# Gated attention: the gate projected as column units inside the heads, heads normalised one by one, third weight tile ahead of X

## The chip, the cores and the metric

The kernel runs on the 8 cores of one Trainium2 chip. Every core computes the first block (gated linear attention, a feed-forward, softmax attention, a second feed-forward) over all 512 tokens; in the second block each core keeps 64 tokens of its own. The metric is the device time of the slowest core in microseconds.

## What is computed

The change lies in the first mixer, `gla_mixer`. With D = 1024, S = 512, 4 heads, key width 128 and value width 256 per head, and chunks of 64 tokens:

```python
proj = h @ w_in                       # q 512, k 512, v 1024, g 1024, r 2*16 columns
la = log_sigmoid(r_dir @ w_up + b_up) / 16          # per head and direction
b = cumsum(la) within a chunk; q_dec = q*exp(b); k_inv = k*exp(-b)
att = where(mask, q_dec @ k_inv.T, 0)               # within a chunk
kv_chunk = (k * exp(b_end - b)).T @ v               # one per chunk
state = exp(b_end)[..., None] * state + kv_chunk    # scan over the 8 chunks
o = att @ v + q_dec @ state_before                  # both directions are added
o = rmsnorm(o, norm_w) * silu(g)                    # per head
x = x + o @ w_out
```

## The kernel before

All weights come as one stream of 128x1024 tiles ("units") through a ring of three buffers: SyncE (SP) loads `w_raw`, ScalarE (ACT) copies it to a rounded `w_hi` (`act_feed`, L389), VectorE (DVE) subtracts to `w_lo` (`dve_feed`, L397), and TensorE (PE) forms hi*hi + hi*lo + lo*hi, 24 matmuls of 128x512 per unit. A buffer is refilled once PE is done with the unit in it. `pe_t_unit` (L419) makes a transposed result, 128 output columns by 512 tokens, in one bank from one unit; `pe_n_pass` (L497) makes 512 output columns for the four token tiles in banks 4 to 7 from four units.

At the start ACT loads x transposed (`x_T`, three transfers) on its own DMA queue, SP loads two weight tiles, waits for the last part of `x_T`, loads X, and goes on with the weights. ACT forms `hT_hi`, DVE `hT_lo`; then ACT squares the four tiles of X (L2308) for the row norms.

The gated attention (`gla_pe`, `gla_act`, `gla_dve`) is written out by hand and has four stages:

- Columns: nine `pe_t_unit`s, q of heads 0 to 3, k of heads 0 to 3, then r. DVE scales each result (L1048, L1052).
- Rows: for each head h the logits of its decays (L842), then a `pe_n_pass` (v, v, g, g). Beside the pass ACT and DVE make the decays of head h: ACT absolute value, exp, ln (L948 to L953), DVE the chunked scan (`cumulate`, L1001 to L1010), ACT four exps (L958 to L962), DVE the operands `qd`, `ki`, `ke` (L1017 to L1020).
- Heads: for each head PE makes scores (L882), the chunks' key-value products (L890, from `keN`, the turned keys), turns the keys of the next head (L871), and makes the outputs (within the chunk L900, from the state L909). DVE masks the scores (L1076), scans the state (`gla_state`, 14 steps of 128x256, L1090 and L1092), copies the keys (L1069) and the outputs (L1108) out of the banks. PE's outputs wait until the scan of the head is through.
- End: the squares of a head are ACT's (L983), the norm and the gate DVE's (L1037): heads 0 to 2 together, head 3 by itself. Then PE transposes the outputs (`pe_transposes`, L591), ACT and DVE split them (L601, L609), and a `pe_n_pass` of two times four units multiplies by `w_out`; it ends in the border to the feed-forward (L449, L463).

Buffers of a stage overlay those of others: `hE_hi` and `hE_lo` lie where q and k of the gated attention are.

Of the kernel before, what the change touches and what calls it, by code (L numbers as in the profile page):

```python
# [22 lines left out]
P = 128  # L23
# [144 lines left out]
def build(nc, T, out):  # L168
    ctx = ExitStack()
    with ctx:  # L170
# [9 lines left out]
        gla_at = ExitStack()  # L180
        St = sb("gla_state", [P, 2, 8, GLA_DV], F32, gla_at)
        keN = sb("gla_keN", [P, 2, S], F32, gla_at)
        gla_at.close()
# [27 lines left out]
        def overlay(*tensors):  # L211
# [12 lines left out]
            ("gla_mask", [P, 2, P], U32), ("gla_gate_up", [P, S]), ("gla_rstd_row", [P, S]))  # L224
        dch = stat[:, 80:144].rearrange("p (b d c) -> p b d c", b=GLA_H, d=2)
# [214 lines left out]
        TO_FFN = Border(True, (2, 3, 4, 5))  # L440
        TO_ATTENTION = Border(False, (0, 1, 2, 3))
# [27 lines left out]
        def pe_n_pass(pe, at, hi, lo, K, nbs, toks=TT, need=None, turn=None):  # L469
# [4 lines left out]
            for nb in range(nbs):  # L474
                k = 0
                group = 0
                while k < K:
# [13 lines left out]
                    for t in range(toks):  # L491
                        if k == 0 and at.njob + nb * toks + t >= toks:
                            pe.wait_ge(n_free, at.njob + nb * toks + t - toks + 1)
                        for kk, part in halves:
                            w0 = part * 512
                            for i, (h, w) in enumerate(((hi, w_hi), (hi, w_lo), (lo, w_hi))):
                                mm = nc.tensor.matmul(PS[4 + t][:, :], h[:, kk, t * P:(t + 1) * P],  # L497
                                                      w[:, s, w0:w0 + 512],
                                                      start=(kk == 0 and i == 0), stop=(kk == K - 1 and i == 2))
# [3 lines left out]
                        elif halves[-1][0] == K - 1:  # L503
                            mm.then_inc(n_ready, 1)
                        if turning and halves[-1][0] == K - 1 and t:
                            pe_turn_late(pe, at, t - 1, at.njob + nb * toks + t, turn)
# [327 lines left out]

        def gla_pe(pe, at):


            def logits(h):
                for d in range(2):
                    if h:  # L840
                        pe.wait_ge(lg_free, 2 * h + d - 1)
                    nc.tensor.matmul(PS[d][:, :], wup[32 * d:32 * d + 16, h * P:(h + 1) * P], r1[32 * d:32 * d + 16, d, :],  # L842
# [23 lines left out]
            def turn_keys(h):  # L866
                for d in range(2):
# [4 lines left out]
                    mm.then_inc(gl_bank, 1)  # L872

            turn_keys(0)
            keys_free = 0
            for h in range(GLA_H):
# [26 lines left out]
                def carried(b, t):  # L903
                    o = slice((t % 2) * 256, (t % 2) * 256 + 256)
                    for c in (2 * t, 2 * t + 1):
                        rows_ = slice((c % 2) * 64, (c % 2) * 64 + 64)
                        ds_ = [d for d in range(2) if (c > 0, c < 7)[d]]
                        for d in ds_:
                            mm = nc.tensor.matmul(b[rows_, o], qd[:, sl, d, c * 64:(c + 1) * 64], St[:, d, c, :],  # L909
# [23 lines left out]
        def gla_act(a, ch, at):  # L933
# [3 lines left out]
            skip_t(at, 9)  # L937
            act_feed(a, at, at.unit + RING)
            at.ring = 2

            def decays(h):

                sl = h
# [3 lines left out]
                for d in range(2):  # L947
                    last = nc.scalar.activation(bb[:, d, :], PS[d][:, :], ACT.Abs, bias=PR(("gla_b_f", "gla_b_b")[d], h))  # L948
# [3 lines left out]
                for d in range(2):  # L952
                    nc.scalar.activation(bb[:, d, :], bb[:, d, :], ACT.Ln, bias=1.0).then_inc(gl_soft, 1)  # L953
                for d in range(2):
                    n = 2 * h + d
                    act_feed(a, at, at.unit + 1 + d + RING)
                    a.wait_ge(gl_scan, n + 1)
                    nc.scalar.activation(qd[:, sl, d, :], bb[:, d, :], ACT.Exp, scale=1.0 / 16)  # L958
                    nc.scalar.activation(ki[:, sl, d, :], bb[:, d, :], ACT.Exp, scale=-1.0 / 16)
                    nc.scalar.activation(dch[:, sl, d, :], bb[:, d, (63, 0)[d]::64], ACT.Exp, scale=1.0 / 16)  # L960
                    a.wait_ge(gl_diff, n + 1)
                    nc.scalar.activation(ke[:, sl, d, :], ke[:, sl, d, :], ACT.Exp, scale=1.0 / 16).then_inc(gl_exp, 1)  # L962

            def projected(nbs, first):

                for nb, t in n_results(a, at, KD, nbs, act_feed):
                    nb += first
                    dst = (v1 if nb < 2 else g1)[:, t, (nb % 2) * 512:(nb % 2) * 512 + 512]
                    nc.scalar.activation(dst, PS[4 + t][:, :], ACT.Copy, scale=stat[:, 12 + t:13 + t]).then_inc(n_free, 1)

            for h in range(GLA_H):
                decays(h)
                projected(1, h)
            a.wait_ge(n_free, at.njob)
            for t in range(TT):
                nc.scalar.activation(g1[:, t, :], g1[:, t, :], ACT.Silu)
            for h in range(GLA_H):
                if h == GLA_H - 1:
                    a.wait_ge(gl_ms, 1)
                    nc.scalar.activation(stat[:, 48:60], stat[:, 32:44], ACT.Sqrt).then_inc(gl_sd, 1)  # L980
# [5 lines left out]
            a.wait_ge(gl_ms, 2)  # L986
# [1524 lines left out]
```

## Time and profile before

| | |
|---|---|
| median of 3 runs | 1723.43 us (1722.88 to 1725.05) |
| profiled execution, its own time | 1735.56 us |
| its span on the slowest core (core 6) | 1733.7 us |
| PE, DVE, ACT busy on core 6 | 1543.8, 918.9, 593.7 us |

The span goes from a core's first to its last instruction. The execution profiled was some 12 us longer than the median of the runs; times within it are read against its own.

### The profile page before, as it was taken

What the parts mean: (1) busy time and instruction counts of PE and PEld (TensorE: products, weight loads), DVE (VectorE), ACT (ScalarE), POOL (GpSimd) and SP (SyncE); (2) the same over time, 40 slices, a digit from 0 to 9 for tenths busy, and PEclk for the clock granted to TensorE, in tenths of its full rate; (3) what the DMA queues carried; (4) which work ended last, traced back from release to release, by engine and by line L of the source; (5) the groups of instructions that cost most, each with busy time, mean ns of one, the idle gap of its engine ahead of it and who ended that gap; (6) DMA issues with size and microseconds to landing.
All of it is one profiled execution on the core that took longest, in us unless ns stands there. A gap on an engine that the chain in (4) does not pass through costs nothing.

```text
span 1733.7 us, 17293 instructions; the slowest of 8 cores (1696.8 to 1733.7 us)
## 1 busy us (share of the span) xinstructions
PE 1543.8 (89%) x6807; PEld 1149.4 (66%) x6807; DVE 918.9 (53%) x1470; ACT 593.7 (34%) x918; POOL 232.6 (13%) x175
## 2 busy tenths in 40 slices
PE   6999889999999999989999999999999997824454
PEld 5777668888888888855688888888866864501111
DVE  3466654666347743586357743775334431476443
ACT  4476023434224433456344422443333421201000
POOL 0000000000000000050000000000235310177760
PEclk9999998889999999989999999999999899966667
DMA  6323002222333332210135333223242149699996
GB/s 220 98 85 97 1 17 71 85 86 85 98 97 91 93 108 84 86 49 1 51 107 158 97 98 97 88 95 109 74 134 88 62 152 334 208 322 336 327 328 222
DMA packets 60417, 218.48 MB, mean 126 GB/s; under 512 B 7120, under 2 KB 8016, under 8 KB 59952
## 3 DMA queue, kind: packets, MB, share of 16 engines
q1 hardware_dynamic: 39024, 143.67, 26.2%
q0 software_dynamic: 18432, 67.12, 11.7%
q10 hardware_dynamic: 2880, 6.59, 1.3%
q8 instruction: 54, 0.88, 0.2%
q14 instruction: 27, 0.22, 0.0%
HBM read 216.96 MB, written 0.26 MB: 125 GB/s over the span
## 4 chain that ended last, share of the span: by engine, by line
PE 78%; DVE 9%; DMA 8%; ACT 2%; issue 2%; POOL 1%; another core or an unknown queue 0%; ACTq 0%; DVEq 0%; POOLq 0%
PE bank L419 34%; PE bank L497 30%; DMA hT_lo_spent<-in_peer_v,ro_experts 3%; PE bank L1219 2%; DMA expert_rows_a<-in_peer_u,ro_experts 1%; DMA tail_ring<-in_tail_weights 1%; DVE gla_state L1092 1%; PE bank L1495 1%; PE bank L1330 1%; PE bank L909 1%; PE bank L900 1%; DVE w_lo L397 1%; PE bank L2037 1%; DMA x_T<-in_weights 1%; DMA X<-in_x 1%
## 5 line engine op out<-in xcount | busy, mean ns | idle before, releaser
L397 DVE TENSOR_TENSOR w_lo<-w_raw,w_hi 128x1024 fp32r<-128x1024 f32 x185 | 228.5, 1235 | 252.1 <-ACT w_hi L389 251.8
L389 ACT ACTIVATE w_hi<-w_raw 128x1024 fp32r<-128x1024 f32 x185 | 194.9, 1054 | 292.5 <-PE bank L497 261.7
L419 PE MATMUL bank<-hT_hi,w_hi 128*128 128x512 f32 x496 | 198.9, 401 | 3.8 <-DVE w_lo L397 3.8
L419 PE MATMUL bank<-hT_lo,w_hi 128*128 128x512 f32 x496 | 198.1, 399 | 0.0
L419 PE MATMUL bank<-hT_hi,w_lo 128*128 128x512 f32 x496 | 198.0, 399 | 0.0
L497 PE MATMUL bank<-w_hi,hT_hi 128*128 128x512 f32 x416 | 167.1, 402 | 1.4 <-DVE hT_lo L1268 1.4
L497 PE MATMUL bank<-w_lo,hT_hi 128*128 128x512 f32 x416 | 165.0, 397 | 0.0
L497 PE MATMUL bank<-w_hi,hT_lo 128*128 128x512 f32 x416 | 164.9, 396 | 0.0
L419 PE MATMUL bank<-hE_hi,w_hi 128*128 128x512 f32 x352 | 141.9, 403 | 0.0
L419 PE MATMUL bank<-hE_hi,w_lo 128*128 128x512 f32 x352 | 141.8, 403 | 0.0
L419 PE MATMUL bank<-hE_lo,w_hi 128*128 128x512 f32 x352 | 141.4, 402 | 0.0
L497 PE MATMUL bank<-w_hi,act_hi 128*128 128x512 f32 x352 | 138.1, 392 | 1.4 <-DVE X L690 0.7
L497 PE MATMUL bank<-w_hi,act_lo 128*128 128x512 f32 x352 | 137.1, 389 | 0.0
L497 PE MATMUL bank<-w_lo,act_hi 128*128 128x512 f32 x352 | 137.0, 389 | 0.0
L419 PEld LDWEIGHTS bank<-hT_hi,w_hi 128*128 128x128 f32 x496 | 96.5, 195 | 27.6 <-DVE w_lo L397 4.7
L419 PEld LDWEIGHTS bank<-hT_lo,w_hi 128*128 128x128 f32 x496 | 96.4, 194 | 20.4
L419 PEld LDWEIGHTS bank<-hT_hi,w_lo 128*128 128x128 f32 x496 | 96.2, 194 | 20.5
L2265 POOL TENSOR_TENSOR w_hi<-w_raw,zero 128x1024 fp32r<-128x1024 f32 x17 | 32.4, 1904 | 549.8 <-PE bank L497 509.4
L1293 POOL TENSOR_TENSOR at_qn<-at_qkv,at_rstd 128x2048 f32<-128x2048 f32 x1 | 3.6, 3601 | 751.9 <-DVE at_rstd L1416 751.9
L577 DVE TENSOR_TENSOR bank<-bank,own_gate 128x512 f32<-128x512 f32 x93 | 64.8, 696 | 62.3 <-PE bank L419 58.2
L497 PEld LDWEIGHTS bank<-w_hi,hT_hi 128*128 128x128 f32 x416 | 80.1, 192 | 21.4 <-issue 3.3
L497 PEld LDWEIGHTS bank<-w_hi,hT_lo 128*128 128x128 f32 x416 | 80.2, 193 | 16.9
(417 smaller groups left out, 2434.2 us busy)
## 6 DMA issues: line engine op xcount, KB each, us to landing
w_raw<-in_weights SPq DMA_DIRECT2D x202, 512.0 KB, 3.5
tail_ring<-in_tail_weights SPq DMA_DIRECT2D x25, 512.0 KB, 8.3
hT_hi_spent<-in_tail_weights SPq DMA_DIRECT2D x11, 512.0 KB, 12.4
w_raw<-in_tail_weights SPq DMA_DIRECT2D x9, 512.0 KB, 7.5
w_spent<-in_tail_weights SPq DMA_DIRECT2D x9, 512.0 KB, 8.9
hT_lo_spent<-in_tail_weights SPq DMA_DIRECT2D x8, 512.0 KB, 17.7
w_lo_spent<-in_tail_weights SPq DMA_DIRECT2D x6, 512.0 KB, 10.6
X<-in_x SPq DMA_DIRECT2D x1, 2048.0 KB, 9.7
```

The lines of the kernel that those rows point to most:

```text
L389: nc.scalar.activation(w_hi[:, s, :], w_raw[:, s, :], ACT.Copy).then_inc(w_hi_done, 1)
L397: nc.vector.tensor_tensor(w_lo[:, s, :], w_raw[:, s, :], w_hi[:, s, :].bitcast(F32), ALU.subtract).then_inc(w_split, 1)
L419: mm = nc.tensor.matmul(bank[:, :], w[:, s, k * P:(k + 1) * P], h, start=(k == 0 and i == 0), stop=(k == KD - 1 and i == 2))
L497: mm = nc.tensor.matmul(PS[4 + t][:, :], h[:, kk, t * P:(t + 1) * P], w[:, s, w0:w0 + 512], start=(kk == 0 and i == 0), stop=(kk == K - 1 ...
L577: nc.vector.tensor_tensor(b[:, :], b[:, :], rB[:, :], ALU.mult).then_inc(t_scaled, 1)
L900: nc.tensor.matmul(b[:, (t % 2) * 256:(t % 2) * 256 + 256], att[:, d, t * P:(t + 1) * P], v1[:, t, h * 256:(h + 1) * 256], start=(d == 0), ...
L909: mm = nc.tensor.matmul(b[rows_, o], qd[:, sl, d, c * 64:(c + 1) * 64], St[:, d, c, :], start=False, stop=(d == ds_[-1]))
L1092: ins = nc.vector.scalar_tensor_tensor(out=St[:, d, to, :], in0=St[:, d, c, :], scalar=dch[:, h, d, c:c + 1], in1=kv, op0=ALU.mult, op1=AL ...
L1219: mm = nc.tensor.matmul(PS[4 + h % 2][:, :], value(kk, h), pTbuf[:, h % 2, kk, :], start=(kk == 0), stop=(kk == KT - 1))
L1330: return nc.tensor.matmul(bank[:, :], qT[:, h, t * P:(t + 1) * P], kT[:, h // (AT_H // AT_KV), :], start=True, stop=True)
L1495: mm = nc.tensor.matmul(halves(bank)[e], lhs(k), w[:, e * 512:e * 512 + 512], start=(k == 0), stop=(k == KD - 1))
L2265: nc.gpsimd.tensor_tensor(w_hi[:, s, :], w_raw[:, s, :], zeros, ALU.add).then_inc(w_hi_done, 1)
```

## The change

The gate's 1024 columns become eight column units in transposed layout, two in each head: one between the key-value products of the two directions, one before the outputs. The unit order becomes r, q0, k0, q1, k1, ..., v, gate, `w_out`. The logits of heads 0 and 1 are made after the fourth column unit, in banks of their own, and the decays of heads 0 and 1 move into the column stage; only two row passes (v) are left. Outputs are normalised without the gate (`tensor_scalar`), heads 0 and 1, then 2, then 3; PE transposes them in `turn_out`, DVE multiplies bank, gain and gate (`product`), ACT and DVE split the product (`high`, `low`) into `hE` for blocks 0 to 3 and `hT` for 4 to 7. Blocks 0 and 1 are turned within head 3, block 2 before the product with `w_out`, blocks 3 to 7 in its first half. The state and `keN` lie in places of q, k, b and r that are spent. SP loads a third weight tile ahead of X, and ACT splits it ahead of the squares.

```diff
         def gla_pe(pe, at):
...
+                if i == 3:
+                    pe.wait_ge(t_free, 1)
+                    logits(0)
+                    logits(1)
+            pe.wait_ge(t_free, 7)
+            logits(2)
+            at.ring = 2
+            pe.wait_ge(lg_free, 2)
+            pe_n_pass(pe, at, hT_hi, hT_lo, KD, 1, between=lambda group, t: pe.wait_ge(lg_free, 4) if (group, t) == (0, 1) else None)
             pe.wait_ge(t_free, at.tjob)
-            at.ring = 2
-            for h in range(GLA_H):
-                logits(h)
-                pe_n_pass(pe, at, hT_hi, hT_lo, KD, 1)
+            logits(3)
+            pe_n_pass(pe, at, hT_hi, hT_lo, KD, 1)
...
+            def turn_out(k):
+
+                pe.wait_ge(gl_norm, (1, 1, 2, 3)[k // 2])
+                pe.wait_ge(t_free, at.tjob - 1)
...
+                    if d == 0:
+                        pe_t_unit(pe, at)
                 if h + 1 < GLA_H:
                     keys_free = job[0]
                     turn_keys(h + 1)
+                pe_t_unit(pe, at)
+                if h + 1 == GLA_H:
+                    turn_out(0)
+                    turn_out(1)
...
             pe.wait_ge(gl_free, GJ * GLA_H)
-            pe.wait_ge(gl_norm, 1)
-            pe_transposes(pe, at, v1, ks=range(KD - 2))
-            pe.wait_ge(gl_norm, 2)
-            pe_transposes(pe, at, v1, ks=range(KD - 2, KD))
-            pe_n_pass(pe, at, hT_hi, hT_lo, KD, 2, turn=TO_FFN)
+            turn_out(2)
+            at.tr += KD
+            at.fresh = True
+            pe_n_pass(pe, at, hT_hi, hT_lo, KD, 2, turn=GLA_TO_FFN, early=True,
+                      between=lambda group, t: turn_out(O_TURNS[group, t]) if (group, t) in O_TURNS else None)
...
+            def gate(j):
...
+                act_feed(a, at, at.unit + RING)
+                a.wait_ge(t_free, at.tjob)
+                nc.scalar.activation(gT[:, j, :], gT[:, j, :], ACT.Silu)
...
+            def high(k):
...
+                a.wait_ge(t_free, at.tjob)
+                nc.scalar.activation(h_of(k, True)[0], gT[:, k, :], ACT.Copy).then_inc(tr_hi, 1)
...
+            high(0)
+            high(1)
+            squares(GLA_H - 1)
+            roots((3,), 3)
+            for k in range(2, KD):
+                high(k)
...
+            def product(k):
...
+                nc.vector.scalar_tensor_tensor(out=gT[:, k, :], in0=PS[at.tjob % 2][:, :], scalar=PR("gla_norm", k), in1=gT[:, k, :],
+                                               op0=ALU.mult, op1=ALU.mult).then_inc(t_free, 1)
...
+            def low(k):
...
+                nc.vector.tensor_tensor(lo, gT[:, k, :], hi.bitcast(F32), ALU.subtract).then_inc(tr_free, 1)
...
+                    if d == 0:
+                        if h == 3:
+                            normalise((2,), 2)
+                        gated(2 * h)
...
+            for k in range(2, KD):
+                product(k)
+                if k == 2:
+                    mean_squares((3,))
+                if k == 3:
+                    normalise((3,), 3)
+                low(k)
...
-                if u == 1:
+                if u == 2:
                     sp.wait_ge(xt_in[2], 16)
                     sp.dma_start(X[:, :, :], T["x"]).then_inc(x_in, 16)
...
-            act_feed(a, at, 2)
+            act_feed(a, at, RING)
             a.wait_ge(x_in, 16)
             for t in range(TT):
-                if t == 2:
-                    act_feed(a, at, RING)
```

On PE, head 0 of the attention before (scores, key-value products, keys of the next head, first outputs):

```order
L882 MATMUL bank<-gla_qd,gla_ki 128x128 x8
L890 MATMUL bank<-gla_v,gla_keN 128x256 x14
L871 MATMUL bank<-cst,gla_ke 128x128 x8
L900 MATMUL bank<-gla_v,gla_att 128x256 x4
L909 MATMUL bank<-gla_state,gla_qd 64x256 x3
```

The same place of the changed kernel, where L423 is the column unit (24 matmuls, of which the first stands here), L917 and L888 the key-value products and the turned keys:

```order
L909 MATMUL bank<-gla_qd,gla_ki 128x128 x8
L917 MATMUL bank<-gla_v,gla_r 128x256 x7
L423 MATMUL bank<-hT_hi,w_hi 128x512
...
L917 MATMUL bank<-gla_v,gla_r 128x256 x7
L888 MATMUL bank<-cst,gla_ke 128x128 x8
L423 MATMUL bank<-hT_hi,w_hi 128x512
...
L933 MATMUL bank<-gla_v,gla_att 128x256 x4
```

The products are cut in two by a unit, and a second unit stands between the keys and the outputs.

On DVE in the column stage the results and the low parts of the weights stood alone before:

```order
L1048 TENSOR_TENSOR gla_q<-bank,gla_rstd_row 128x512
L397 TENSOR_TENSOR w_lo<-w_raw,w_hi 128x1024
L1048 TENSOR_TENSOR gla_k<-bank,gla_rstd_row 128x512
```

In the changed kernel (L1120 a result, L401 a low part, L1073 to L1082 the scan of head 0, L1089 to L1092 its operands) the same stage has:

```order
L401 TENSOR_TENSOR w_lo<-w_raw,w_hi 128x1024
L1073 TENSOR_SCALAR gla_la<-bank,par 128x512
L1076 TENSOR_TENSOR gla_la<-gla_la,gla_b 128x512
L1078 SCALAR_TENSOR_TENSOR gla_b<-cst,gla_la 128x512
L1082 TENSOR_TENSOR gla_ke<-gla_b 128x512
L1120 TENSOR_TENSOR gla_k<-bank,gla_rstd_row 128x512
...
L1089 SCALAR_TENSOR_TENSOR gla_qd<-gla_q,gla_qd 128x512
L1091 TENSOR_TENSOR gla_ki<-gla_k,gla_ki 128x512
L1092 TENSOR_TENSOR gla_ke<-gla_k,gla_ke 128x512
```

Four scans and four sets of operands now stand among the results and the low parts that PE waits for.

On ACT, at the start, before (L389 a weight tile, L2308 the squares of X, L641 the root):

```order
L389 ACTIVATE w_hi<-w_raw 128x1024
L2308 ACTIVATE gla_g,stat<-X 128x1024 x2
L389 ACTIVATE w_hi<-w_raw 128x1024
L2308 ACTIVATE gla_g,stat<-X 128x1024 x2
L641 ACTIVATE stat<-stat 128x4
L389 ACTIVATE w_hi<-w_raw 128x1024 x3
```

And changed:

```order
L393 ACTIVATE w_hi<-w_raw 128x1024 x2
L2436 ACTIVATE gla_g,stat<-X 128x1024 x4
L649 ACTIVATE stat<-stat 128x4
L393 ACTIVATE w_hi<-w_raw 128x1024 x3
```

The third tile's split no longer stands behind the wait for X.

## Rows read from the trace of the kernel before

**Rows 1.** The page's chain that ended last, by engine.

```profile
PE 78%; DVE 9%; DMA 8%; ACT 2%; issue 2%; POOL 1%; another core or an unknown queue 0%; ACTq 0%; DVEq 0%; POOLq 0%
```

**Rows 2.** Span and mean granted clock of the slowest core.

```profile
core 6: 1733.7 us, clock 0.929
```

**Rows 3.** Waits of PE, core 6, 0 to 420 us: total, times, longest.

```profile
PE bank L419 <- DVE w_lo L397: 3.8, 2, 3.6
PE bank L900 <- DVE gla_state L1092: 3.6, 4, 1.0
PE bank L591 <- DVE hT_lo L609: 2.8, 1, 2.8
PE bank L890 <- DVE gla_state L1092: 2.2, 4, 0.8
PE bank L871 <- DVE gla_state L1092: 1.7, 3, 0.6
PE bank L909 <- DVE gla_state L1092: 1.6, 1, 1.6
PE bank L842 <- DVE gla_r L1052: 1.5, 1, 1.5
```

**Rows 4.** Stretches, core 6: length; busy PE, PEld, DVE, ACT, POOL; clock; DMA.

```profile
29.20:71.40 42.20, 40.73 (x176) 33.42 (x176) 17.60 (x22) 10.78 (x13) 0.00 (x0) 0.96 0.35 113
71.40:165.30 93.90, 93.82 (x400) 74.11 (x400) 59.89 (x72) 64.88 (x92) 0.00 (x0) 0.98 0.29 90
182.40:199.40 17.00, 14.95 (x97) 10.66 (x97) 10.74 (x20) 1.71 (x8) 0.00 (x0) 1.00 0.00 0
218.40:244.20 25.80, 19.52 (x122) 15.02 (x122) 21.26 (x45) 9.38 (x26) 0.00 (x0) 0.93 0.00 1
```

**Rows 5.** Chain that ended last, core 6: start, length, what.

```profile
37.26 32.69 PE bank L419 x144
...
72.53 23.58 PE bank L497 x96
...
120.20 21.98 PE bank L497 x96
...
235.98 1.72 ACT gla_ki L983 x8
```

**Rows 6.** Start, core 6, by time: ACT's first square, third weight tile; DVE's fourth tile.

```profile
24.76 1.06 ACT L2308 ACTIVATE gla_g<-X 128x1024 f32<-128x1024 f32 x1 [6.25 <-DMA X<-in_x]
...
26.85 1.04 ACT L389 ACTIVATE w_hi<-w_raw 128x1024 fp32r<-128x1024 f32 x1
...
31.73 1.22 DVE L397 TENSOR_TENSOR w_lo<-w_raw,w_hi 128x1024 fp32r<-128x1024 f32 x1
```

**Rows 7.** DMA queues, core 6, 4 to 8 us: packets, MB, share.

```profile
q10 hardware_dynamic: 177, 0.53, 45.3%
q1 hardware_dynamic: 163, 0.57, 43.1%
```

**Rows 8.** DVE by line, core 6, 165.3 to 240 us: busy, mean ns, idle before.

```profile
L1092 DVE SCALAR_TENSOR_TENSOR gla_state<-gla_state,stat,bank 128x256 f32<-128x256 f32 x48 | 23.1, 480 | 2.8
...
L1108 DVE COPY gla_v<-bank 128x512 f32<-128x512 f32 x8 | 5.5, 690 | 14.3 <-PE bank L909 14.3
```

**Rows 9.** Head 3's end, core 6, by time: ACT's table load, PE's transposes.

```profile
221.02 1.28 ACT L980 ACT_TABLE_LOAD   x1
...
236.00 1.97 PE L591 MATMUL bank<-cst,gla_v 128*128 128x128 f32 x16 [0.80 <-DVE gla_v L1108]
240.77 3.47 PE L591 MATMUL bank<-cst,gla_v 128*128 128x128 f32 x16 [2.80 <-DVE hT_lo L609]
```

**Rows 10.** Stretches with clock, the first for core 0, the others core 6.

```profile
250.60:411.70 161.10, 160.31 (x718) 131.22 (x717) 101.63 (x130) 68.74 (x97) 0.00 (x0) 1.00 0.29 92
...
73.20:76.60 3.40, 3.40 (x9) 2.66 (x9) 0.00 (x0) 3.35 (x5) 0.00 (x0) 0.50 0.42 154
250.60:411.70 161.10, 160.83 (x632) 133.78 (x632) 87.89 (x111) 59.53 (x86) 0.00 (x0) 0.81 0.25 79
```

More of the change, by code:

```diff
@@ L224, in build, with state @@
             ("gla_mask", [P, 2, P], U32), ("gla_gate_up", [P, S]), ("gla_rstd_row", [P, S]))
+        keN = r1
+        state_places = [x[:, e * GLA_DV:(e + 1) * GLA_DV] for x in (q1[:, 2, :], q1[:, 3, :], k1[:, 2, :], k1[:, 3, :], la[:, :], bb[:, 0, :], bb[:, 1, :])
+                        for e in range(2)]
+        def state(d, c):
+            return state_places[7 * d + c - (1, 0)[d]]
+        gT = g1[:, :, :].rearrange("p t (a x) -> p (t a) x", x=S)
         dch = stat[:, 80:144].rearrange("p (b d c) -> p b d c", b=GLA_H, d=2)
@@ L467, in pe_turn_late, with pe_n_pass @@
                 at.tr += KD - EARLY
-        def pe_n_pass(pe, at, hi, lo, K, nbs, toks=TT, need=None, turn=None):
+        def pe_n_pass(pe, at, hi, lo, K, nbs, toks=TT, need=None, turn=None, early=False, between=None):
             base = at.unit
@@ L504, in pe_n_pass @@
                             mm.then_inc(n_ready, 1)
+                        if between and nb == 0:
+                            between(group, t)
                         if turning and halves[-1][0] == K - 1 and t:
@@ L936, in gla_act, with softplus @@
             act_rstd_row(a, gla_rB, 7, 1)
[L937 to L943, printed above, removed]
+            act_feed(a, at, at.unit + 4 + RING)
+            def softplus(h):
                 a.wait_ge(lg_bank, 2 * h + 2)
@@ L947, in decays @@
                 for d in range(2):
-                    last = nc.scalar.activation(bb[:, d, :], PS[d][:, :], ACT.Abs, bias=PR(("gla_b_f", "gla_b_b")[d], h))
+                    last = nc.scalar.activation(bb[:, d, :], PS[LOGIT_BANKS[h][d]][:, :], ACT.Abs, bias=PR(("gla_b_f", "gla_b_b")[d], h))
                 ch.link(last)
@@ L985, in gla_act @@
                 last.then_inc(gl_ss, 1)
-            a.wait_ge(gl_ms, 2)
-            nc.scalar.activation(stat[:, 60:64], stat[:, 44:48], ACT.Sqrt).then_inc(gl_sd, 1)
-            act_transposed(a, at, lambda k: PR("gla_norm", k))
+            def high(k):
+                at.tjob += 1
+                a.wait_ge(t_free, at.tjob)
+                nc.scalar.activation(h_of(k, True)[0], gT[:, k, :], ACT.Copy).then_inc(tr_hi, 1)
+                at.tr += 1
+            for h in range(GLA_H):
+                if h == 2:
+                    roots((0, 1), 1)
+                if h == 3:
+                    roots((2,), 2)
+                gate(2 * h)
+                gate(2 * h + 1)
+                if h + 1 < GLA_H:
+                    squares(h)
+            high(0)
[4 more added lines that the diff above has]
+                high(k)
+                if k == KD - 2:
+                    act_feed(a, at, at.unit + 1 + RING)
             ffn_load(a, 0)
-            act_border(a, ch, at, KD, lambda k: PR("norm_ffn", k), TO_FFN)
+            act_border(a, ch, at, KD, lambda k: PR("norm_ffn", k), GLA_TO_FFN)
         def gla_dve(v, ch, at):
@@ L1053, in gla_dve @@
             last.then_inc(t_free, 1)
+            fed(2)
+            projected(q1[:, 0, :])
+            fed(3)
+            projected(k1[:, 0, :])
+            projected(q1[:, 1, :])
+            fed(4)
+            cumulate(0, 0)
+            projected(k1[:, 1, :])
+            fed(5)
+            cumulate(0, 1)
+            projected(q1[:, 2, :])
+            fed(6)
+            operands(0, 0)
+            operands(0, 1)
+            projected(k1[:, 2, :])
+            fed(7)
+            projected(q1[:, 3, :])
+            cumulate(1, 0)
+            fed(8)
+            cumulate(1, 1)
+            projected(k1[:, 3, :])
+            operands(1, 0)
+            operands(1, 1)
             dve_feed(v, at, at.unit + RING)
             at.ring = 2
-            for h in range(GLA_H):
+            for h in range(2, GLA_H):
                 for d in range(2):
@@ L1103, in gla_dve @@
                     job += 2
-                else:
-                    normalise(range(GLA_H - 1), 1)
+                if h == 2:
+                    normalise((0, 1), 1)
+                gated(2 * h + 1)
+                if h == 3:
+                    product(0)
+                    product(1)
+                    low(0)
+                    low(1)
                 for j in range(2):
```

113 lines of the change are left out of this document (66 added, 47 removed).

## The prediction, made before the changed kernel ran

> **What bounds the kernel now.** I read the chain that ended last first. It lies on PE for 78% [rows 1], so a change gains where PE waits or has its lower clock, and PE's own work costs what it costs. Next the spans: core 6 is the slowest, with a mean granted clock of 0.929 [rows 2]; that is a matter of its own, taken up below. Then PE's waits up to 420 us: seven kinds with 17.2 us together [rows 3]. The reader is to see three places in them. One is 3.6 us on a weight tile's low part at the start. One is 1.5 us on `gla_r` ahead of the logits. The rest, 11.9 us, lies in the heads and behind them: waits for the state's scan (3.6, 2.2, 1.7, 1.6) and for the split of the transposed outputs (2.8); the wait for the last head's output adds 0.8 [rows 9]. The stretch of a whole head shows it again: 17.00 us long, PE busy for 14.95, DVE for 10.74 [rows 4]. Neither is full; they take turns. In the rows stage PE is busy for 93.82 of 93.90 us [rows 4], so the eight gate units done there have nothing to hide and cost their full price, while they would fit into the waits of the heads.
>
> **PE's work stays the same.** Eight gate units leave as two row passes, 2 x 21.98 = 43.96 us, and come back as eight column units: 144 matmuls in 32.69 us are six units, so 5.45 us each, 43.6 us [rows 5]. Four logits and eight blocks of transposes are as many as before. So the sum is one of waits. It is made against the profiled execution (span 1733.7, time 1735.56) and then taken to the median of the runs, 1723.43.
>
> **Start.** ACT's split of the third tile stands behind the wait for X, which ended at 24.76, and behind two squares: 26.85 [rows 6]. Now it stands ahead, so unit 2 follows unit 1 without the wait of 3.6 us. What is late next is unit 3: its low part ended at 31.73 + 1.22 = 32.95 [rows 6], behind squares, root and the memset. One 1.04 us tile leaves the squares, so 31.9. Against that, the third tile's 0.5 MB now goes ahead of X and beside `x_T`, on which unit 0 and X's issue wait. From 4 to 8 us the two queues have 45.3% and 43.1% of the DMA engines and together 1.10 MB in 4 us [rows 7]; at that rate 0.5 MB is 1.8 us, of which I charge 1.6 to `x_T` and to X (bounds: 0 if the tile finds idle engines, 1.8 if all of it goes ahead). PE had unit 2 behind it, and the norm's small matmuls, at 37.26 - 0.25 = 37.0 [rows 5]. It now does units 1 and 2 back to back, 2 x 5.45, and would start unit 3 at about 33.2; its tile is there at 31.9 + 1.6 = 33.5. Gain 3.4 us (2 to 5).
> The Trainium skill ("DMA: Bandwidth & Descriptors", Queues, rings and completion order) has each DMA engine go round between the queues with work, packet by packet. By that rule, the trace agrees (45.3% and 43.1%), the tile on SP's queue slows `x_T` and does not merely follow it.
>
> **Columns and rows.** The logits of heads 0 and 1 no longer wait for r, which is the first unit: 1.5 us [rows 3]. Core 6 then had a granted clock of 0.50 from 73.2 to 76.6 [rows 10], the level of 1.2 GHz, and its first pass took 23.58 instead of 21.98 [rows 5]: 1.6 us more. With no wait ahead of it I count that back too. Against it stands a denser DVE. Over the rows stage DVE was busy 59.89 us, of which 16 low parts of 1.22 are 19.5; the other 40.4 are 10.1 per head [rows 4, 6]. Two heads, 20.2 us, join the 17.60 us of the column stage: 37.8 of 42.2 [rows 4]. PE has a ring of three tiles there, two units or 10.9 us of slack, and DVE waits in order for ACT's ln and exps. Going through the queue with these durations, the low parts come 0.8 to 5 us ahead of the unit that needs them; the tightest are the third and the fourth unit of the first v pass (0.8 and 1.0 us). I allow 0.4 us of stalls. Gain 1.5 + 1.6 - 0.4 = 2.7 us (bounds: -3, if DVE falls behind by a scan and operands more than I think, to 3.1).
>
> **Heads 0 to 2.** In a head PE now has 14.95 us of old work [rows 4] and two units, 25.85 together. DVE has 10.74, two gate results of about 0.69 like a 128x512 copy [rows 8] and two low parts of 1.22: 14.6. It also waits for each gate unit in its order, so I went through one head from its scores: scores and four products to 4.0, unit to 9.4, products and keys to 12.5, unit to 17.95, outputs to 26.0. DVE scans the first direction by 6.8, takes the gate result at 9.5, the low part by 11.8, scans the second by 15.5, turns the keys by 16.8. The outputs ask for both scans at about 19.9, after their first four matmuls: no wait is left. The scan's waits per head (2.05 us: 17.00 - 14.95) go, 6.15 in three heads: gain 6.2 us. Even if the scan of a direction came 3 us later it would stay hidden.
>
> **Head 3 and the end.** The stretch 218.4 to 244.2 has PE busy for 19.52 of 25.80 [rows 4]: 6.3 us of waits. The last 16 transposes took 3.47 where the first took 1.97 [rows 9]; 1.5 more. Together 7.8 us could go. What stays or is new: turn 1 waits for the last gate result, 0.3; turn 2 waits for the last output's copy, 0.8 as now; and block 3. Its low part stands behind the last head's squares, a table load of 1.28 [rows 9], root, mean, reciprocal and four scalings on ACT and DVE. Counted from the last copy: squares 1.72 [rows 5], load and root to 3.3, block 2 to 4.6, block 3's product 5.3, normalising (four at 0.40; an instruction of this form is not in the trace, bounds 0.2 and 0.48 [rows 8]) to 7.1, low part 7.8. PE's first group takes 5.45 and three turns of 0.5 and asks at 7.0: 0.8 us. Blocks 4 to 7 need a product, ACT's half and a low part each, about 2.1 us in turn, while PE spends 2.9 us per block: hidden, unless DVE is late by more than 1 us. Gain 7.8 - 1.9 = 5.9 us (4 to 7).
> The Trainium skill ("ScalarE: Activation LUTs", What ACT_TABLE_LOAD costs) gives a switch of table sets 1283 ns and another 1380 ns of drain. The row shows 1.28 us, and I go by it; with the drain block 3 would come 1.4 us later and the sum be 16.8. Three of the four more table loads lie in heads in which ACT is busy 1.71 of 17 us [rows 4].
>
> **Sum.** 3.4 + 2.7 + 6.2 + 5.9 = 18.2 us: the profiled execution would be 1717.4 and the median 1705.2; I say 1705. Everything behind is PE's chain again and moves up as it is; the border's blocks 0 to 3 only change places (`hT` for `hE`), at no cost, as both are spent by then.
>
> **Rivals.**
> *DVE in the column stage is the bound.* For it: 37.8 of 42.2 us, in order, with waits for ACT between. Against: ten us of slack. If it falls behind, PE waits for two or three low parts, 2 to 3 us each; gain 10 to 13, 1710 to 1713. Chance 0.15.
> *The units don't fill the waits.* PE could wait in the heads at other places: a gate unit holds up DVE, which holds the scan. For it: DVE takes gate and low part before the second scan. Against: 3 us of room. It would leave start and rows alone: 1723.4 - 6.1 = 1717. Chance 0.07.
> *More clock comes back.* Core 6 lost 1.6 us to its spell of 0.50. Another one or two and no charge for `x_T`: 1697 to 1700. Chance 0.05.
> *The clock falls instead: slower.* From 250.6 to 411.7 core 6 had 0.81 and 632 matmuls, core 0 1.00 and 718 [rows 10]: 12.0% or 19.3 us lost. The changed kernel runs PE without a gap from the start to the feed-forward. If that brings this clock on the slowest core of every execution where it was not, and from the heads on (85 us more, 10.2 us), the time is 1705 + 29.5 = 1734.5. It decides against the change from 18.2 / 0.120 = 152 us of such clock. Against: core 0 did the same dense work beside it with 1.00. Shorter stretches end in between. Chance 0.09: 0.06 slower, 0.02 the same, 0.01 faster by a little.
> The Trainium skill ("TensorE: Matmul & The Clock Gate", Seeing it yourself) has a current limiter that takes a whole die to 13/16 once three cores run dense matmuls, and holds it while the load lasts. By that rule this rival is the rule and not the exception; the trace shows 0.81 on core 6 for 161 us and not on core 0, so it bears this out in part only.
>
> **Numbers.** The forecast, 1700 to 1709, has 0.64. The range 1699 to 1714 adds the DVE rival (0.15) and a part of the third (0.03); outside lie the rest of it, the unfilled waits and the clock, 0.18. A change under 0.2% (3.4 us) can't be told from none in this kernel. Faster: 0.64 + 0.15 + 0.07 + 0.05 + 0.01 = 0.92; same 0.02; slower 0.06.
>
> **What would show it.** PE's waits from 25 to 37 us gone (a stall under 1.5 us ahead of unit 3); `x_T` about 1.6 us later; no wait ahead of the logits; heads 0 to 2 at 25.9 us each with no wait on the state; the last head's product with `w_out` with one stall of about 0.8 us at its second group; the feed-forward some 18 us earlier than now. It would be wrong if PE waits on low parts in the column stage, if the outputs wait for the scan, or if the slowest core's granted clock falls.

## The result, and the profile after

The changed kernel took 1702.37 us (median of 4 runs, 1699.07 to 1705.8), the kernel before 1723.43 (three runs, 1722.88 to 1725.05; a fourth one, at 1786.6 us, counts as slow and is left out, as slow ones are from all ratios here). That is 21.1 us between the medians; the ratio is 0.9869, 95% interval 0.9849 to 0.9888. The prediction was 1705 (1699 to 1714). The profiled execution took 1700.24 us. Its cores, as the list of spans has them (the slowest is now core 3, and core 6 of [rows 2] is the first to end):

```profile
core 3: 1698.4 us, clock 0.940
...
core 6: 1683.9 us, clock 0.946
```

PE's waits from 0 to 420 us on core 3, where [rows 3] had seven kinds (total, times, longest). The very first wait, for the first weight tile, is in neither list: 9.2 us before on core 6, 10.8 now on core 3.

```profile
PE bank L423 <- DVE hT_lo L2455: 1.8, 2, 1.6
PE bank L423 <- DVE w_lo L401: 1.0, 2, 0.8
PE bank L888 <- issue: 0.8, 1, 0.8
PE bank L897 <- DVE gla_v L1231: 0.8, 1, 0.8
PE bank L468 <- DVE X L698: 0.8, 2, 0.4
PE bank L897 <- DVE gla_g L1120: 0.5, 1, 0.5
```

No wait on the state's scan, none on the split of the outputs, none ahead of the logits. What stays stands at the start (`hT_lo`, `w_lo`), at the last copy (0.8) and at turn 1 (`gla_g`, 0.5). Stretches of core 3: the rows stage, one head, the last head (columns as in [rows 4]):

```profile
71.50:116.00 44.50, 44.50 (x193) 35.11 (x192) 36.10 (x45) 33.50 (x51) 0.00 (x0) 0.99 0.32 95
148.09:173.88 25.79, 25.79 (x145) 19.56 (x145) 14.50 (x24) 4.87 (x12) 0.00 (x0) 1.00 0.13 41
199.68:227.00 27.32, 26.06 (x144) 19.46 (x144) 17.95 (x33) 9.02 (x17) 0.00 (x0) 1.00 0.13 39
```

A head lasts 25.79 us with PE busy throughout and DVE for 14.50; the prediction had 25.9 and 14.6. Next, where the gain lies. The table gives medians over the eight cores, read from PE's instructions: the first scores of head 0, the first scores of head 3, and the first turned block of X at each border.

| us | before | after | after, second chip |
|---|---|---|---|
| start to scores of head 0 | 167.7 | 119.8 | 117.2 |
| heads 0 to 2 | 51.5 | 77.3 | 77.3 |
| head 3 and product, to the border | 53.0 | 58.3 | 58.3 |
| border to border, first feed-forward | 359.0 | 355.4 | 355.3 |
| border to border, attention | 215.9 | 215.9 | 215.9 |
| border to border, second feed-forward | 359.0 | 359.9 | 359.0 |

With two row passes (44.0) out of the first line, six gate units (32.7) in the second and two (10.9) in the third, the first three lines give 3.9 (6.5 on the second chip), 6.9 and 5.6 us. The first line is the least sure: its single cores run from 164.2 to 169.5 us before and from 117.1 to 123.8 after. The fourth line gives 3.6 us that no step of the prediction has. (The 359.9 in the last line is the middle between cores 0 to 3, with 361 us and a short stretch at a lower clock, and cores 4 to 7, with 359.0.) The chain that ended last shows it as two pieces of the same count on core 3, before and then after:

```profile
301.68 116.04 PE bank L419 x504
...
478.25 121.59 PE bank L419 x528
```

```profile
285.61 114.28 PE bank L423 x504
```

Same matmuls, no wait, clock 1.00, and 1.76 us less for 504 of them.

### The profile page after: what moved, and what is told of

The parts are those of the page before. It is cut to its first block, busy times and chain, and to the rows that moved or that the text cites. A ratio compares the mean times of both kernels' runs of the same rounds, so it can differ in the third digit from the quotient of the medians.

```text
span 1698.4 us, 17325 instructions; the slowest of 8 cores (1683.9 to 1698.4 us)
## 1 busy us (share of the span) xinstructions
PE 1518.6 (89%) x6807; PEld 1131.0 (67%) x6807; DVE 925.2 (54%) x1488; ACT 594.5 (35%) x919; POOL 228.9 (13%) x175
## 4 chain that ended last, share of the span: by engine, by line
PE 78%; DVE 7%; DMA 6%; POOL 3%; issue 2%; ACT 2%; another core or an unknown queue 1%; ACTq 0%; POOLq 0%; DVEq 0%
PE bank L423 36%; PE bank L503 27%; PE bank L1349 2%; DMA tail_ring<-in_tail_weights 1%; DMA hT_lo_spent<-in_peer_v,ro_experts 1%; PE bank L1625 1%; PE bank L1460 1%; PE bank L942 1%; DMA x_T<-in_weights 1%; PE bank L933 1%; PE bank L917 1%; DMA hT_hi_spent<-in_peer_v,ro_experts 1%; DVE w_lo L401 1%; DMA w_raw<-in_peer_v,ro_experts 1%
## 5 line engine op out<-in xcount | busy, mean ns | idle before, releaser
L401 DVE TENSOR_TENSOR w_lo<-w_raw,w_hi 128x1024 fp32r<-128x1024 f32 x185 | 228.4, 1236 | 218.1 <-ACT w_hi L393 217.8
L423 PE MATMUL bank<-hT_hi,w_hi 128*128 128x512 f32 x736 | 291.5, 396 | 2.9 <-DVE hT_lo L2455 1.8
L423 PE MATMUL bank<-hT_lo,w_hi 128*128 128x512 f32 x736 | 289.8, 394 | 0.0
L423 PE MATMUL bank<-hT_hi,w_lo 128*128 128x512 f32 x736 | 289.7, 394 | 0.0
L423 PEld LDWEIGHTS bank<-hT_hi,w_hi 128*128 128x128 f32 x736 | 140.2, 190 | 38.3 <-issue 3.6
L423 PEld LDWEIGHTS bank<-hT_hi,w_lo 128*128 128x128 f32 x736 | 140.2, 190 | 29.4
L423 PEld LDWEIGHTS bank<-hT_lo,w_hi 128*128 128x128 f32 x736 | 140.2, 190 | 28.5
L503 PE MATMUL bank<-w_hi,hT_hi 128*128 128x512 f32 x320 | 127.2, 397 | 1.4 <-DVE hT_lo L1398 1.4
L2167 PE MATMUL bank<-hT_hi_spent,ro_diag 128*64 128x512 f32 x80 | 29.8, 901 | 75.3 <-DVE ro_diag L2294 59.8
L503 PEld LDWEIGHTS bank<-w_hi,act_hi 128*128 128x128 f32 x352 | 66.1, 188 | 16.6 <-DVE X L1317 1.6
L503 PEld LDWEIGHTS bank<-w_hi,act_lo 128*128 128x128 f32 x352 | 66.1, 188 | 13.8
L503 PEld LDWEIGHTS bank<-w_lo,act_hi 128*128 128x128 f32 x352 | 66.1, 188 | 13.2
```

The lines of the kernel that those rows point to most:

```text
L401: nc.vector.tensor_tensor(w_lo[:, s, :], w_raw[:, s, :], w_hi[:, s, :].bitcast(F32), ALU.subtract).then_inc(w_split, 1)
L423: mm = nc.tensor.matmul(bank[:, :], w[:, s, k * P:(k + 1) * P], h, start=(k == 0 and i == 0), stop=(k == KD - 1 and i == 2))
L503: mm = nc.tensor.matmul(PS[4 + t][:, :], h[:, t * P:(t + 1) * P], w[:, s, w0:w0 + 512], start=(kk == 0 and i == 0), stop=(kk == K - 1 and ...
L2167: mm = nc.tensor.matmul(halves(6)[nb], diag[:, s % DIAG_RING, :], v_rows(s)[:, nb * 512:nb * 512 + 512], start=(s == 0), stop=(s == SLOTS ...
```

## Experiments

The runs were made on two other chips than the first (1 to 3 on the second, 4 to 7 on the third), so stages are compared by profile, and times only as ratios to before of the same series. Medians are over the eight cores, read as in the table. The changed kernel itself was among them; beside experiments 1 to 3:

> The changed kernel as it is, once more, beside the others on the same chip: 0.9869 of the kernel before, as measured, so that parts of it can be compared with the whole.

Measured 0.9771 (0.9693 to 0.985). On the third chip, beside experiments 6 and 7, it was 0.9869 (0.981 to 0.9927). The gain in time thus depends on the series, by more than any term of the prediction; the section on the clock comes back to it.

**1. The start alone.** In the kernel before, `if u == 1:` ahead of X became `if u == 2:`, and `act_feed(a, at, RING)` went ahead of the wait for X.

> The kernel before with the start of the change alone: SP loads the third weight tile ahead of X, and ACT splits all three tiles ahead of the squares of X. Nothing else is changed. By the prediction PE's wait of 3.6 us on the third tile's low part goes, a stall under 1.5 us ahead of unit 3 takes its place, x_T comes up to 1.6 us later, and the kernel is 3.4 us faster (2 to 5; ratio about 0.998). Rival: the third tile takes the DMA engines from x_T and from X, PE starts later by what it no longer waits, and the gain is under 1 us.

Measured 0.993 of before (0.9888 to 0.9971), more than the 0.998 that was expected. The stages below give the start 3 to 4 us, so the rest is not its work. PE's waits on core 3, first of before, then of this kernel:

```profile
PE bank L419 <- DVE w_lo L397: 5.1, 2, 4.9
```

```profile
PE bank L419 <- DVE w_lo L397: 1.3, 2, 1.1
PE bank L700 <- DVE stat L674: 0.9, 1, 0.9
PE bank L419 <- DVE hT_lo L2325: 0.7, 1, 0.7
```

And the last part of `x_T` in the chain of both (start, length):

```profile
2.15 13.69 DMA x_T<-in_weights
```

```profile
2.15 15.01 DMA x_T<-in_weights
```

The transfer is 1.3 us longer on this core and some 1.7 in the median (from 13.2 to 14.9), where 1.6 were charged; 3.8 us of the wait for the tile go, and 1.4 come back in two smaller waits. The scores of head 0 come at 164.4 instead of 167.7 (medians): 3.3 us. The kernel of experiment 2, with the old start on the same chip as this one, has 168.3: 4.0 us. Single cores scatter by 5 to 7 us (core 3 itself, shown above, gains 1.6), but both medians lie in the 2 to 5 that were forecast, so the step holds. The Trainium skill ("DMA: Bandwidth & Descriptors", Queues, rings and completion order) lets the engines go round between queues; the longer `x_T` agrees.

**2. The exchange of places alone.** In the kernel before, transposed outputs 0 to 3 go to `hE`, and:

```diff
-                    pe_t_unit(pe, at, early=True)
+                    pe_t_unit(pe, at, early=layer == 1)
```

> The kernel before with the exchange of places alone: the transposed outputs of blocks 0 to 3 go to hE instead of hT, the product with w_out reads them there, the border writes all of the feed-forward's input to hT, and the first feed-forward's column units read hT alone. The prediction gave this no cost and no gain: 0 us. The theory formed from the two traces: a matmul whose moving tile is hE starts 0.233 us after the one before it, one whose moving tile is hT 0.227 us; 43 column units of 12 such matmuls make 516, so the first feed-forward is 3.4 to 3.7 us shorter and the kernel faster by as much; the product with w_out, where hE is the stationary side, stays as long as it was. Rival: the shorter feed-forward of the changed kernel comes from the state in which PE reaches it, and this kernel gains nothing.

Measured 0.9986 (0.9948 to 1.0024), too wide for 3.6 us. The profile decides (core 5, chain):

```profile
302.13 114.28 PE bank L419 x504
...
476.93 119.68 PE bank L419 x528
```

The first feed-forward is 355.4 instead of 359.0 us from border to border (medians) and the second stays 359.0, so the 3.6 us of the table's fourth line come from the exchange. Part of it is given back: the stage with the product goes from 52.0 to 53.1 us on the fastest core. That was expected to cost nothing. Some 0.5 us of it are explained: `hE` is now the stationary side of 96 of the product's 192 matmuls (blocks 0 to 3), and these start 0.232 instead of 0.227 us apart.

**3. The gate units ahead of the heads.** In the changed kernel both `pe_t_unit`s of a head were taken out and

```diff
+            for _ in range(2 * GLA_H):
+                pe_t_unit(pe, at)
             job = [0]
```

> The changed kernel with its eight gate units, their results and their silu all ahead of the heads, and nothing between the parts of a head. PE's work is the same, so by the prediction only the waits on the state come back: heads 0 to 2 take 17.0 us each again, 2.05 us of them waits, and the last head as much or more: 8.2 us slower than the changed kernel (8 to 12). Rival: the units do not fill waits, they only move them, and the time is within 2 us of the changed kernel's. A third possibility is that DVE, which is relieved in the heads by two low parts and two gate results each, makes the heads shorter than 17.0 us.

Measured 0.9827 (0.9783 to 0.987), against 0.9771 for the changed kernel beside it. One head, core 3:

```profile
177.80:194.80 17.00, 14.95 (x97) 10.67 (x96) 10.76 (x20) 1.71 (x8) 0.00 (x0) 1.00 0.00 0
```

It is the head of [rows 4] again, 17.00 us with PE busy for 14.95. The waits on the state are back (3.0, 2.7, 2.2 and 1.7 us). From the scores of head 0 to the border this kernel needs 52.0 + 51.0 = 103.0 us, and 43.6 for the units ahead: 146.6, the changed one beside it 135.5. That is 11.1 us, in the upper part of what was expected. The units do fill waits. A part of the 11.1 is clock: seven of the eight cores have 0.50 for 3.4 us from 224 to 229 us on, and the changed kernel has none there.

**4. The blocks turned ahead of the product.** In the changed kernel:

```diff
-            turn_out(2)
+            for k in range(2, KD):
+                turn_out(k)
```

> The changed kernel with blocks 2 to 7 of the gated attention's output all turned ahead of the product with w_out, as before the change; blocks 0 and 1 stay in head 3, and the units stay in the heads. Each block is a chain of a turn, a product on DVE, ACT's half and DVE's, about 2.1 us, with two banks, so PE waits ahead of the product: 4 to 6 us slower by the prediction's account of the end. For the clock: in all three profiled executions of kernels with the old end two to four cores had a granted clock of 0.81 for 161 us from 247 to 251 us on, and in none of the three with the new end. If the waits at the end of the gated attention bring this about, such a stretch comes back here, with up to 19 us on its cores; if something else does, it does not.

Measured 0.9923 (0.9896 to 0.9949). Wait and stretch on core 3:

```profile
PE bank L896 <- DVE gla_g L1168: 5.9, 4, 3.0
```

```profile
226.00:236.20 10.20, 7.57 (x23) 5.89 (x24) 5.97 (x13) 2.53 (x4) 0.00 (x0) 0.50 0.00 0
```

Head 3 and product take 67.7 instead of 58.3 (medians): 9.4 us. 5.9 are the waits. The rest lies in the 10.2 us in which the clock is at 0.50, 1.2 GHz, from the end of the first of these waits (3.0 us) on. So here the waits cost their own length and half as much again; I had priced the waits alone, 4 to 6. No core has 0.81 in the first feed-forward behind it.

**5. More work for DVE in the column stage.** Four times more in the changed kernel:

```diff
+            ch.link(nc.vector.memset(att[:, :, :], 0.0))
```

> The changed kernel with 3.7 us more work for DVE in the column stage: the memset of gla_att (0.92 us) four times more, twice ahead of the result of the sixth column unit behind r, twice behind the last. The output is the same. In the changed kernel the low parts of the third and the fourth unit of the first v pass come 1.4 and 1.3 us ahead of PE. If DVE's order is what limits there, as in the rival of the prediction, PE now waits 3.7 - 1.3 = 2.4 us on low parts in the first v pass, or somewhat less where DVE had idle time. If the slack is larger than that (DVE waits for ACT in any case), PE waits under 0.5 us.

```profile
PE bank L503 <- DVE w_lo L401: 1.7, 1, 1.7
```

The run has one execution and no ratio. 3.7 us of work make a wait of 1.7 on core 3; from the first logits to the border it is 214.8 instead of 212.8 us. The rival "DVE in the column stage is the bound" was thus 3.7 - 2.0 = 1.7 us of DVE's work away.

**6. Where the tiles lie.** Four kernels tell why a matmul from `hE` is slower. (Their expectations, as that of experiment 2, count a feed-forward between the late blocks of two borders, 366.1 or 369.8 us; between the first blocks, as in the table, it is 355.3 or 359.0.) The first reads no `hE` in the second feed-forward; a block lies four places further in `hT`:

```diff
+        def turned_h(k):
+            s = (k + EARLY) % KD
+            return hT_hi[:, s, :], hT_lo[:, s, :]
```

> The changed kernel with the second feed-forward's input in hT alone as well: the outputs of attention heads 4 to 7 go to a tile of their own in the place of at_qr, the border writes its first four blocks to the places 4 to 7 of hT and the last four to the places 0 to 3, and no column unit reads hE. The same matmuls, transposes and copies run in the same order. If the tile from which a matmul streams sets its duration (0.233 us from hE, 0.227 us from hT), the second feed-forward is 3.5 to 3.7 us shorter, 366.1 instead of 369.8 us from border to border, and the kernel 3.6 us faster than the changed one (ratio to it about 0.998). If only the first feed-forward had something to gain, nothing changes.

The second moves the place of `hE`:

```diff
+        sb("shift", [P, 32])
+
         XN, = overlay(
```

> The changed kernel with everything behind the first 110,592 bytes of a partition, hE with it, moved up by 128 bytes; nothing else is changed. hE_hi and hE_lo begin at multiples of 8192 bytes in the changed kernel, hT_hi and hT_lo 128 bytes behind a multiple of 16384 + 16384. If it is this placing within a small power of two that makes matmuls from hE slower, the second feed-forward falls from 369.8 to about 366.1 us between its borders. If it is the region of memory, or what the other engines do beside it, it stays at 369.8.

The third and fourth set all tiles by two such gaps, of 128 and 384 bytes, or of 384 and 128:

> The changed kernel with 128 bytes left free ahead of hE and all that shares its place, and 384 ahead of act_hi and what shares its place, so that hT, hE, act_hi, act_lo, w_hi and w_lo all begin 128 bytes behind a multiple of 512; no instruction is changed. From the two traces and from the kernel shifted by 128 bytes: a matmul takes 0.227 us where its stationary and its moving tile have the same place within 512 bytes, and 0.232 to 0.233 us where they differ. If that is the rule, the second feed-forward takes 366.1 us between its borders, the first as well, the 192 matmuls of the gated attention's output that hold hE are 1 us shorter together, and the kernel is 4.7 us faster than the changed one. If the shift by 128 bytes helped for another reason, some of the three does not come.

> As the kernel in which all tiles lie at 128 within 512 bytes, but hE and its place at 384, act_hi and act_lo at 128. If places that are equal within 256 bytes are enough, matmuls from hE take 0.227 us and the second feed-forward 366.1; if they must be equal within 512 bytes, 0.232 and 369.8.

The same pieces of the second feed-forward on core 3, the column units (x528) and the product behind them (x120), for the changed kernel on the second chip:

```profile
1029.57 121.59 PE bank L423 x528
1151.15 27.21 PE bank L503 x120
```

the kernel that reads `hT` alone:

```profile
1026.30 119.68 PE bank L431 x528
```

the one shifted by 128 bytes, where `act_hi` is shifted too:

```profile
1032.01 119.69 PE bank L425 x528
1151.70 27.91 PE bank L505 x120
```

all at 128, and `hE` at 384:

```profile
1028.98 119.68 PE bank L427 x528
1148.66 27.21 PE bank L507 x120
```

```profile
1025.94 119.68 PE bank L427 x528
1145.62 27.21 PE bank L507 x120
```

Two things are to be seen. The shift that brings `hE` from 0 to 128 makes its matmuls as fast as those from `hT`; the same shift brings `act_hi` from 128 to 256, and now the product, in which it is the stationary side and the weights at 128 stream, is 0.70 us longer. And 384 against 128 is as good as 128 against 128. So it is neither the region nor what the other engines do beside it, but the tile's place within 256 bytes: with the weights at 128, a matmul starts 0.227 us after the one before where its other tile lies at 128 or 384, and 0.230 to 0.234 us where that lies at 0 or 256. I read this as "the places of the two tiles must be equal within 256 bytes". The weights lie at 128 in every run, though, so a second reading fits as well and was not tested: that any tile at a multiple of 256 bytes is slow, wherever the other lies. A kernel with weights and `hE` both at 0 would tell them apart. One expectation missed: the gated attention's product with `hE` at 128 was to be 1 us shorter, and its stage went from 58.3 to 58.1. Half of the miss is a wrong count: 96 and not 192 of its matmuls hold `hE`, which makes 0.5 us. These do fall from 0.232 to 0.227 us; why 0.2 us come of it and not 0.5, is open.

The kernel that reads `hT` alone was 0.9847 of before (0.9801 to 0.9893), the one with all tiles at 128 0.9856 (0.9779 to 0.9933), beside the changed kernel's third series:

> The changed kernel as it is, beside the others on the same chip, for a direct comparison with the kernel in which all tiles lie at 128: slower than that one by 4.7 us if the matmuls' durations are all that differs.

Measured 0.9869 (0.981 to 0.9927). The whole times can't tell 1.3 parts in a thousand apart. (The kernels shifted by 128 bytes and with `hE` at 384 have one execution each.) By the profile the second feed-forward takes 355.2 us instead of 359.0 between its borders, so with all at 128, as with `hE` at 384, this stage is 3.7 us shorter than in the changed kernel, but that the kernel beats it in time was not measured.

**7. The last two blocks turned late, in the kernel before.** Blocks 6 and 7 of [rows 9]'s transposes moved into the first half of the product:

```diff
-            pe_transposes(pe, at, v1, ks=range(KD - 2, KD))
-            pe_n_pass(pe, at, hT_hi, hT_lo, KD, 2, turn=TO_FFN)
+            pe_n_pass(pe, at, hT_hi, hT_lo, KD, 2, turn=TO_FFN, between=turn_last)
```

> The kernel before with one thing changed at the end of the gated attention: the last head's blocks 6 and 7 are turned within the product with w_out, behind its first and in its second group, instead of ahead of it. PE no longer waits 2.8 us for the split between transposes and product: 3 to 5 us faster by the prediction's account of the end. For the clock: in all three profiled executions with the old end, two to four cores had a granted clock of 0.81 for 161 us, beginning 6 to 8 us behind that wait; in the kernel with the waits put back into the new end none had. If this stretch belongs to the wait and to the jump from it into the product, it is gone here and the slowest core is some 19 us faster as well; if it belongs to the gated attention of before as a whole (heads with waits, four row passes ahead), it is still there on two or more cores.

Measured 1.0013 (0.9973 to 1.0053): nothing. The wait is still there:

```profile
PE bank L593 <- DVE hT_lo L611: 2.8, 1, 2.8
```

It belongs to blocks 4 and 5, which wait for a bank, and the stage takes 52.9 us, where before has 53.0. I had read it as a wait of the last two. No core had the stretch of 161 us behind it, but in this series most executions of before end at 1717 to 1726 us with a clock of 0.93 to 0.95 on the slowest core and may not have had it either, so this run says nothing on the cause.

## The clock

The first kernel of the second chip shows the stretch of [rows 10] again, on cores 0, 1, 6 and 7 and not on core 3:

```profile
248.60:410.00 161.40, 161.13 (x634) 133.96 (x633) 87.58 (x111) 59.26 (x85) 0.00 (x0) 0.81 0.25 79
```

```profile
248.60:410.00 161.40, 160.61 (x721) 131.50 (x720) 98.95 (x126) 67.43 (x95) 0.00 (x0) 1.00 0.29 88
```

It came in three of the four profiled executions with the old heads and end (before, start alone, places alone; not with the late turns), each time on pairs of cores (6 and 7; 0, 1, 6, 7; 2 and 3). It came in none of ten profiled executions with the new code, in which PE has no such wait or, in 3 and 4, waits as well. Later in the span 0.81 is not gone: from about 1400 us on eight of the fourteen, six of them with the new code, have it on pairs of cores again, in pieces of up to 100 us. Core 3 of the changed kernel over the same time:

```profile
249.00:410.00 161.00, 160.21 (x726) 132.42 (x725) 105.64 (x136) 70.78 (x100) 0.00 (x0) 1.00 0.32 97
```

Instead its profile has shorter stretches, on the first die of 15 us, here from 59.8:

```profile
59.80:74.90 15.10, 15.10 (x58) 12.15 (x58) 10.20 (x15) 9.37 (x13) 0.00 (x0) 0.81 0.24 71
```

They are a part of why its first line in the table is 119.8 and not 117.2: cores 0 to 3, which have them, need 120.4 to 123.8 us, the others, with 5 to 11 us of 0.81, 117.1 to 119.1. The third profile of the changed kernel, with no 0.81 there, has 118.6, so the rest is scatter of the start. What brings on the long stretch stays open: it is not the wait at the end by itself, as 4 shows.

The level of 0.50 tells more than the prediction took from it. Between 25 and 430 us the profile of before has 17 stretches of it, of 3.4 or 6.8 us, on every core at least one; eight lie near 30 us and five near 242 us, where PE has waited. The prediction counted one of them, 1.6 us on core 6. The first profile of the changed kernel has one, the second and the third have none. So a part of what the stages gained is clock that came back with the waits; how much, no run separates.

## Why the prediction was right, and where it was off

**Start**: 3.4 forecast, 3.3 to 4.0 by experiment 1. `x_T` paid some 1.7, where 1.6 were charged.

**Columns and rows**: 2.7 forecast. With the start they were to give 6.1; 3.9 in the profile with 0.81 at 30 and 59 us, 6.5 and 5.1 in the two later ones. Between 3.9 and 6.5 the chip and the clock decide, so the 2.7 is borne out only roughly. The stall of 0.4 did not come: the third and fourth unit of the first v pass had 1.3 us each to spare, where I had 0.8 and 1.0.

**Heads 0 to 2**: 6.2 forecast, 6.9 measured, no wait on the state left.

**Head 3 and the end**: 5.9 forecast, 5.6 measured. The last copy's 0.8 stayed, turn 1 waits 0.5 instead of 0.3, and block 3's stall of 0.8 did not come. By these the gain should have been 7.8 - 1.3 = 6.5; 0.5 of the missing 0.9 are the 96 matmuls that hold `hE`, the rest is open. DVE, ACT and PE on core 3:

```profile
226.29 0.69 DVE L1231 COPY gla_v<-bank 128x512 f32<-128x512 f32 x1 [2.28 <-PE bank L942]
...
232.28 1.14 DVE L1109 TENSOR_SCALAR gla_v<-gla_v,stat 128x256 f32<-128x256 f32 x4
233.34 0.68 DVE L1177 TENSOR_TENSOR hE_lo<-gla_g,hE_hi 128x512 fp32r<-128x512 f32 x1
```

```profile
228.75 1.28 ACT L1027 ACT_TABLE_LOAD   x1
230.05 0.21 ACT L1027 ACTIVATE stat<-stat 128x4 f32<-128x4 f32 x1
```

```profile
234.17 0.47 PE L503 MATMUL bank<-w_hi,hE_hi 128*128 128x512 f32 x1
```

The low part ends at 234.02, 7.04 us behind the copy, and PE asks at 234.17: 0.15 us in time. I had 7.8, since I priced four scalings at 0.40 each; they take 1.14 together. The chain is the one described, and its margin was luck. The root starts 0.02 us behind the table load; the drain of 1380 ns that the Trainium skill ("ScalarE: Activation LUTs", What ACT_TABLE_LOAD costs) adds is not seen here, and with it the stall would have been some 1.2 us, by an estimate from that figure and the 0.15.

**The border's blocks "only change places, at no cost"**: this step failed. They give 3.6 us, as experiment 2 shows, because 43 column units now read `hT` alone, which lies at 128 as the weights do, where half of their matmuls read `hE`, which lies at 0. No view of before was asked for it; the row was there: 121.59 us for 22 units are 5.53 each, beside the 5.45 of [rows 5].

**The sum**: the terms forecast came to 3.9 + 6.9 + 5.6 = 16.4 us in the profile and to 19.0 on the second chip, instead of 18.2. With 3.6 for the places that is 20.0 and 22.6; measured were 21.1 between the medians. So it is partly luck that the median came within 3 us of the forecast: in the profile the three terms alone are 1.8 us short, and a term that the prediction put at nothing fills the gap. Against before's profiled execution the changed kernel is 35.3 us faster, not 18.2. The forecast there kept the 0.81 of core 6, worth 19.3 us, and it did not come. That is the rival "the clock falls" with its sign turned. On the second chip it shows in the times as well: 0.9771 is some 40 us of 1737, and the slowest core of before's executions has a granted clock of 0.92 to 0.93 there, which fits a stretch of 0.81 in each, though only the profiled ones show where their clock fell. The rule of the Trainium skill ("TensorE: Matmul & The Clock Gate", Seeing it yourself), by which dense matmuls on three cores bring 13/16 to a die and hold it, is borne out in one thing only, the 15 us on all four cores of the first die in the changed kernel's first profile. Otherwise it is not: PE is denser now on all eight cores, the long stretch is gone from the feed-forward, and it used to come to pairs of cores.

## What to carry to other kernels

Work of PE without a dependence belongs into its waits: 43.6 us of units made heads and end only 135.6 - 104.5 = 31.1 us longer, and a wait can cost half as much again by the clock behind it (9.4 us for 5.9, experiment 4). Count a buffer's address among what an edit changes: compare the duration of one unit from each place that it is read from, before a move is priced at nothing. A chain whose margin is a few tenths needs a duration from a row of its own form, or a range that holds both signs.

## What the runs showed of the hardware

- A matmul of 128x128 by 128x512 (fp32r), with the weights 128 bytes behind a multiple of 512, starts 0.227 us after the one before it where its other tile lies at 128 or 384, and 0.230 to 0.234 us where that lies at 0 or 256, as moving tile (`hE`) and as stationary one (`hE`, `act_hi`): 1.76 us in 504, of which half were affected. Whether the two tiles must match or a multiple of 256 is bad in itself was not tested.
- In experiment 4 the clock fell to 0.50 at the end of the first wait, of 3.0 us: 5.9 us of waits cost 9.4.
- 0.81 came to pairs of neighbouring cores: for 161 us from 247 to 251 us on in three of four executions with the old heads and end and in none of ten of the others, and in shorter pieces from about 1400 us on in eight of the fourteen. In one execution of the changed kernel it came for 15 us at a time to all four cores of a die.
